# Two row buffers in other places, and a quarter of the merge products moved behind the first head's scores

## The chip, the cores and the metric

One core of one Trainium2 chip. The metric is the device time of one execution in microseconds. The kernel before was run three times. Another execution was profiled, and all rows below come from that one.

## The reference, cut to what matters

Two blocks work on 256 tokens of width 1024, all in float32. The first block (two hybrid layers) and most of the second (modulation, an mLSTM branch `m` and an attention branch `a`) are not touched. The part around the change is the merge of the two branches and the PEER layer behind it:

```python
y   = (sigmoid(g_m) * (m @ w_bm) + sigmoid(g_a) * (a @ w_ba)) @ w_out
x   = x + g1 * y
h   = rms(x) * norm_g * (1 + scale) + shift
# PEER, for each token: 8 heads, each with 16 experts out of 128 * 128
q   = (h @ w_query).reshape(T, 8, 2, 128)
s   = einsum('mhpd,hpnd->mhpn', q, sub_keys)
s1, i1 = top_k(s[:, :, 0], 16); s2, i2 = top_k(s[:, :, 1], 16)
cand   = s1[..., :, None] + s2[..., None, :]
top, pos = top_k(cand, 16)                   # idx: the experts behind pos
w   = softmax(top) * gelu(einsum('hkd,d->hk', expert_u[idx], h))
x   = x + g2 * einsum('hk,hkd->d', w, expert_v[idx])
```

## The kernel before, in words

The 256 tokens are two tiles (t = 0, 1) of 128 partitions. Each engine has a hand-written program, and they meet through semaphores. SyncE loads weights of 2 MB into a ring of three slots, in the order of `loads`; a load waits until the last user of its slot is done (`chunk_last`, L1164).

**PSUM banks.** `job` (L517) hands out banks. Those of kind "rot" go round six banks by count, in the order of TensorE's program, and TensorE waits at `job` until the earlier user of that bank has been freed by the engine that read it:

```python
bank, nth = (n % NBANK, n // NBANK) if kind == "rot" else (NBANK + n % NACC, n // NACC)
...
    pe.wait_ge(bank_free[bank], nth)
```

**The merge.** `branch("bm", mT, half, t)` (L947) forms `m @ w_bm` for one half of the width and one tile: four blocks of 128 columns with four products each (two passes in float32, so 32 instructions). VectorE's `merge(half, t)` (L2145) multiplies it with the gate and so frees the bank (`merge_gate`), then adds it to `mrgT` (`merge_add`, semaphore `mrg`). `out_rows(half, t)` of TensorE (L1028) forms the product with `w_out`, and for half 0 waits for `mrg`; VectorE's `out_rows` (L2149) adds it to x.

**From tile 0 to the first indices.** For tile 0 the order on TensorE is (L1093 to L1114): `bm` of tile 0, its out products, `bm` of tile 1, then `modulated_transposes(0)` (h2, eight transposes at L577), `head_queries(0)`, `head_scores(0)`, `rows_back(0)` (the modulated tile back to rows: two banks, four transposes each), the out products of tile 1, queries and scores of head 1. VectorE's `first_eight` (L2241) takes the best eight of head 0 from the scores and makes eight indices (`idx_first`). The rest of head 0's choice gives the second eight (`idx_ready`). `weigh` (L2297) then does, for each gathered row, a dot product with h2 (L2308) and the small steps around the gelu with ScalarE. ScalarE makes a diagonal matrix of each weight (L1559), and TensorE adds the row's value part to the sums by a product with that diagonal (L1123).

**The gather.** A row is, for one rank of one head, 128 tokens by 2048 numbers (u and v of the expert): 1 MB. There are 2 * 8 * 16 = 256 rows, numbered from 0. GpSimd issues one indirect DMA for each (L2413, the last four at L2417 and L2423). `new_slots` says which of the 18 buffers (`pair`) are new at which row, and otherwise the buffer longest unused is taken again. At row 0 there are nine: 0, 17, the two of the ring slot with `wo2` half 0, 3, 4, 5, and the two (6, 16) in `const`. A first use waits for what `freed_by` names, a later one for `row_used`, which TensorE raises at L1127. Between the rows TensorE also has fillers (`plan`): the queries of the other heads and of tile 1.

**Places.** Buffer 0 is in the first 2048 columns of the arena, where `mT` is. Buffers 3, 4 and 5 are the columns 21648 to 27792. `mrgT` is in the columns 24064 to 26112, so it covers parts of buffers 4 and 5. The gates that the merge reads are in the columns 19968 to 24064.

Of the kernel before, what the change touches and what calls it, by code (L numbers as in the profile page):

```python
# [22 lines left out]
D = 1024  # L23
KC = D // P
S = 256
TT = S // P
# [15 lines left out]
ARENA = 28540  # L42
# [107 lines left out]
def program(nc, a, out):  # L150
# [13 lines left out]
    with ctx:  # L164
# [125 lines left out]
        rows_at = used["a"]  # L290
# [7 lines left out]
        g_rows = [g_diag[:, j * 512:(j + 1) * 512] for j in range(2)]  # L298
        spread_rows = [arena[:, rows_at + j * 512:rows_at + (j + 1) * 512] for j in (0, 1, 2, 3, 4, 7)] + g_rows

        mrgT = arena[:, rows_at:rows_at + 2 * D].rearrange("p (k s) -> p k s", k=KC)
        gates_t = gates.rearrange("p j c -> p (j c)").rearrange("p (n s) -> p n s", n=16)


# [52 lines left out]
        def slots_in(chunk):  # L357

            p = place[chunk][0]
            return {IN_CONST: [6, 16], IN_ARENA: [1, 2]}.get(p, [7 + 2 * p, 8 + 2 * p])  # L360

        LAST_EARLY = 17
        freed_by = {n: ("wo2", 1, 1) for n in [3, 4, 5] + slots_in(("wo2", 0, 1))}
        freed_by.update({n: ("wo2", 0, 1) for n in slots_in(("wo2", 0, 0))})
        freed_by.update({n: ("pq", c, 3, 1) for c in (1, 2, 3) for n in slots_in(("pq", 0, c))})
        freed_by.update({n: ("ps", 1, 3) for n in (13, 14, 15)})
        new_slots = {0: [0, 17] + slots_in(("wo2", 0, 0)) + [3, 4, 5] + slots_in(("wo2", 0, 1)),
                     78: slots_in(("pq", 0, 1)), 95: slots_in(("pq", 0, 2)), 112: slots_in(("pq", 0, 3)), 122: [13, 14, 15]}
        slot_of, use_no, last_user, fresh = [], [], {}, []
        for n in range(ROWS):  # L370
# [145 lines left out]
        def _(pe):  # L516
            def job(name, kind="rot"):  # L517
                n = count[kind]
                count[kind] += 1
                bank, nth = (n % NBANK, n // NBANK) if kind == "rot" else (NBANK + n % NACC, n // NACC)  # L520
                jobs[name] = Done(bank, nth)
                if nth:
                    pe.wait_ge(bank_free[bank], nth)
                return psum[bank]

            def finish(ins, name):
                ins.then_inc(bank_full[jobs[name].bank], 1)
# [416 lines left out]
                if n % 4 == 3:  # L944
                    w_used(("w2", 0, 6 + c), ("gate", n))

            def branch(name, src, half, t):  # L947

                wb = weights(("br", 0, half)).rearrange("p (k c) -> p k c", k=KC)
                k0 = 0 if name == "bm" else 4  # L950
                bank = job((name, half, t))
                for q in range(4):
                    for k in range(4):
                        ins = pe.matmul(bank[:, q * P:(q + 1) * P], wb[:, k0 + k, q * P:(q + 1) * P], src[:, k, t * P:(t + 1) * P],  # L954
                                        start=(k == 0), stop=(k == 3))
                finish(ins, (name, half, t))

            def mlstm_scores(h):
                for t in range(TT):
# [140 lines left out]
            out_rows(1, 0)  # L1100
            taken(pe, ("mT", 1))
            branch("bm", mT, 0, 1)
            branch("bm", mT, 1, 1)
            for half in range(2):
                w_used(("br", 0, half), ("bm", half, 1))
            modulated_transposes(0)
            head_queries(0)
            pe.wait_ge(sem("in_sk"), 16)
            head_scores(0)
            rows_back(0)  # L1110
            out_rows(0, 1)
            out_rows(1, 1)
# [469 lines left out]
        def _(dve):  # L1582
# [580 lines left out]
            rms_begin(sumsq[:, 0:1], 5)  # L2163
            merge(0, 1)
            rms_end(h2, 0)
            merge_gate(1, 1)
            modulated("pT", 0, 1, 3, 0, S)
            merge_add(1, 1)

            def step(ins):  # L2170

# [179 lines left out]
                    link(tt(x3[:, t, c], x3[:, t, c], scaled, ALU.add), "result")  # L2351

            first_eight()
            for part in (3, 4, 5):
                choose(0, part)
            settle()
# [14 lines left out]
        @block.gpsimd  # L2371
        def _(pool):
            asked = [0]

            def root(cols):
                asked[0] += 1
                pool.wait_ge(sem("var_ready"), asked[0])
                pool.tensor_tensor(rstd[:, 0:cols], var[:, 0:cols], half8[:, 0:cols], ALU.pow).then_inc(sem("root_done"), 1)  # L2378

            pool.wait_ge(sem("in_const"), 32)  # L2380
            for cols in (4, 4, 1, 1):
                root(cols)
            root(2)
            pool.wait_ge(sem("root_done"), asked[0])
            pool.dma_start(ctx_scratch.rearrange("o (t p) -> p (o t)", p=P), rstd[:, 0:TT],
                           allow_slow_non_contiguous=True).then_inc(sem("ctx_root_out"), 16)
            pool.dma_start(hT[:, :, 0:S], a["ctxT"]).then_inc(sem("in_ctxT"), 16)
            pool.wait_ge(sem("ctx_root_out"), 16)
            pool.dma_start(ctx_root, ctx_scratch.to_broadcast([P, S])).then_inc(sem("ctx_root"), 16)
            for cols in (4, 4, 1, 1):  # L2390
                root(cols)
            for cols in (1, 1, 8, 8, 8, 4, 4, 1):
                root(cols)

            for head in range(TT * EH):
                if head:
                    pool.wait_ge(sem("idx_ready"), head + 1)
                else:
                    pool.wait_ge(sem("idx_first"), 1)
                for r in range(TOPK):  # L2400
                    at = head * TOPK + r
                    if at == TOPK // 2:
                        pool.wait_ge(sem("idx_ready"), 1)
                    here = slot_of[at]
                    if at == 11:
                        root(1)
                    if use_no[at]:
                        pool.wait_ge(sem("row_used"), max(n for n in range(at) if slot_of[n] == here) + 1)
                    elif here in freed_by:
                        full(pool, freed_by[here])  # L2410
                    s = (head % 2) * TOPK + r
                    if at < APART:
                        pool.indirect_dma_start(out=pair[here], out_offset=None, in_=a["peer_uv"],  # L2413
                                                in_offset=bass.IndirectOffsetOnAxis(ap=idx[:, s:s + 1], axis=0)
                                                ).then_inc(sem(f"row_full{here}"), 16)
                        continue
                    pool.indirect_dma_start(out=u_row[here], out_offset=None, in_=a["peer_uv"],  # L2417
                                            in_offset=bass.IndirectOffsetOnAxis(ap=idx[:, s:s + 1], axis=0)
                                            ).then_inc(sem(f"row_full{here}"), 16)
                    for n in ([at - LEAD] if at < ROWS - 1 else range(at - LEAD, ROWS)):  # L2420
                        if n >= APART:
                            s = n % (2 * TOPK)
                            pool.indirect_dma_start(out=v_row[slot_of[n]], out_offset=None, in_=a["peer_uv"],  # L2423
                                                    in_offset=bass.IndirectOffsetOnAxis(ap=idx[:, s:s + 1], axis=0),
                                                    element_offset=D).then_inc(sem(f"values_full{slot_of[n]}"), 16)
# [82 lines left out]
```

## Time and profile before

| | us |
|---|---|
| median of three runs | 1283.92 |
| lowest and highest | 1282.06, 1284.8 |
| the profiled execution, its own time | 1283.81 |
| its span, first to last instruction | 1281.9 |
| TensorE busy | 1148.2 |
| VectorE busy | 860.2 |
| ScalarE busy | 311.8 |
| GpSimd busy | 338.3 |

The span is 1.9 us less than the execution's own time, for what lies around the instructions. Times in the rows count from the start of the span. A busy share says how long an engine had an instruction, not that the kernel waited for it. The gathers take the second half of the span, from about 618 to 1264 us. In the views, PE is TensorE's products, DVE VectorE, ACT ScalarE, POOL GpSimd, SPq SyncE's queue.

### The profile page before, as it was taken

Reading aid. Unit: us, or ns where it says so; the run is one execution under the profiler, and the core shown is the slowest. Engines: PE = TensorE matmul, PEld = TensorE weight load, DVE = VectorE, ACT = ScalarE, POOL = GpSimd, SP = SyncE. Lnnn points to the kernel's source line nnn. Section 1 sums busy time; section 2 is a strip of 40 time slices with the busy share of each in tenths; the row PEclk is TensorE's granted clock in tenths of the full one; section 3 lists DMA queues with packets and bytes.
Section 4 is the critical chain, followed back from the end, with each engine's and each line's share of the span. In section 5 each row is a group of like instructions: output and inputs, shape, how many; then the busy total and the mean of one; then the engine's idle time right before and its main releaser. Section 6 shows DMA issues by size and latency. Waiting matters only on the chain.

```text
span 1281.9 us, 14904 instructions
## 1 busy us (share of the span) xinstructions
PE 1148.2 (90%) x5224; PEld 705.8 (55%) x5224; DVE 860.2 (67%) x2305; ACT 311.8 (24%) x1005; POOL 338.3 (26%) x285
## 2 busy tenths in 40 slices
PE   8999999999999999999999889899786877777777
PEld 5876758867855678887656454445232323222222
DVE  1747745275545687873788777778778777777655
ACT  0115300234211133330232222222222222222222
POOL 0000000000001000000434544556644554555430
PEclk9999999899999999999999999999999999999999
DMA  8771156842343567533899999999999999999994
GB/s 333 312 263 67 66 197 241 285 148 100 125 197 123 218 209 270 208 145 128 329 425 424 425 424 426 424 423 424 424 423 422 424 423 425 423 423 423 424 424 197
DMA packets 54825, 391.25 MB, mean 305 GB/s; under 512 B 8120, under 2 KB 10680, under 8 KB 15840
## 3 DMA queue, kind: packets, MB, share of 16 engines
q0 software_dynamic: 37792, 269.63, 50.7%
q1 hardware_dynamic: 16960, 120.68, 25.1%
q8 instruction: 41, 0.67, 0.2%
q14 instruction: 32, 0.26, 0.1%
HBM read 389.22 MB, written 1.07 MB: 304 GB/s over the span
## 4 chain that ended last, share of the span: by engine, by line
PE 53%; DMA 34%; DVE 9%; ACT 2%; issue 1%; POOL 0%; SPq 0%; DVEq 0%; ACTq 0%; POOLq 0%
DMA wring<-peer_uv_in,arena 16%; PE bank L548 16%; PE bank L542 13%; PE bank L1123 9%; DMA arena<-peer_uv_in,arena 7%; DMA const<-peer_uv_in,arena 5%; DMA hT<-peer_uv_in,arena 5%; PE bank L954 2%; PE bank L1034 2%; PE bank L577 2%; DVE arena L1592 1%; PE bank L614 1%; PE bank L600 1%; PE bank L770 1%; DVE arena L1600 1%
## 5 line engine op out<-in xcount | busy, mean ns | idle before, releaser
L1123 PE MATMUL bank<-arena 128*128 128x512 f32 x460 | 217.8, 609 | 48.1 <-ACT arena L1559 48.0
L548 PE MATMUL bank<-hT,wring 128*128 128x256 f32 (+1 forms) x1344 | 245.0, 341 | 0.8 <-ACT arena L1345 0.8
L548 PEld LDWEIGHTS bank<-hT,wring 128*128 128x128 f32 x1344 | 216.3, 191 | 34.6 <-issue 13.7
L1123 PE MATMUL bank<-wring,arena 128*128 128x512 f32 x340 | 163.1, 614 | 38.4 <-ACT arena L1559 38.4
L2413 POOL DMA_INDIRECT arena<-peer_uv_in,arena x114 | 140.5, 1232 | 156.5 <-PE bank L1123 129.1
L2308 DVE CUSTOM_DVE_ANT_0 arena<-arena 128x1024 f32<-128x1024 f32 x115 | 140.3, 1222 | 52.4 <-DMA arena<-peer_uv_in,arena 52.3
L1123 PEld LDWEIGHTS bank<-arena 128*128 128x128 f32 x460 | 84.0, 192 | 163.6 <-issue 86.3
L2378 POOL TENSOR_TENSOR small<-small,const 128x1 f32<-128x1 f32 (+3 forms) x18 | 16.2, 899 | 576.9 <-DVEq L1604 260.3
L2308 DVE CUSTOM_DVE_ANT_0 wring<-wring,arena 128x1024 f32<-128x1024 f32 x85 | 103.8, 1223 | 43.7 <-DMA wring<-peer_uv_in,arena 43.6
L1123 PEld LDWEIGHTS bank<-wring,arena 128*128 128x128 f32 x340 | 62.5, 193 | 127.7 <-ACT arena L1559 63.9
L2413 POOL DMA_INDIRECT wring<-peer_uv_in,arena x84 | 104.8, 1248 | 93.2 <-PE bank L1123 85.5
L1235 ACT ACTIVATE arena<-bank 128x512 f32<-128x512 f32 (+4 forms) x147 | 63.6, 453 | 240.9 <-PE bank L548 110.3
L1559 ACT ACTIVATE arena<-const,arena 128x128 f32<-128x128 f32 x256 | 88.9, 394 | 114.1 <-DVE arena L1600 111.2
L1551 ACT ACTIVATE arena<-arena 128x2 f32<-128x2 f32 x129 | 26.2, 203 | 315.4 <-DVE arena L2308 315.2
L542 PE MATMUL bank<-wring,hT 128*128 128x512 f32 (+2 forms) x288 | 100.4, 505 | 0.6 <-DVE arena L1592 0.6
L1123 PE MATMUL bank<-const,arena 128*128 128x512 f32 x160 | 74.6, 601 | 16.5 <-ACT arena L1559 16.5
L1600 DVE SCALAR_TENSOR_TENSOR arena<-arena 128x2 f32<-128x2 f32 (+6 forms) x300 | 58.7, 200 | 27.5 <-ACT arena L1551 11.9
L542 PEld LDWEIGHTS bank<-wring,hT 128*128 128x128 f32 x288 | 53.9, 190 | 41.2 <-issue 35.6
L1592 DVE TENSOR_TENSOR arena<-arena 128x2 f32<-128x2 f32 (+5 forms) x203 | 54.1, 273 | 13.3 <-ACT small L1235 7.1
L2308 DVE CUSTOM_DVE_ANT_0 const<-const,arena 128x1024 f32<-128x1024 f32 x40 | 48.7, 1222 | 18.6 <-DMA const<-peer_uv_in,arena 18.6
L1123 PEld LDWEIGHTS bank<-const,arena 128*128 128x128 f32 x160 | 28.8, 190 | 56.0 <-issue 28.5
L1653 DVE CUSTOM_DVE_ANT_0 wring<-wring,arena 128x1024 f32<-128x1024 f32 x48 | 57.4, 1223 | 1.9 <-DMA wring<-ada_in 1.1
(240 smaller groups left out, 1356.0 us busy)
## 6 DMA issues: line engine op xcount, KB each, us to landing
wring<-w_in SPq DMA_DIRECT2D x22, 2048.0 KB, 9.5
wring<-ada_in SPq DMA_DIRECT2D x12, 2048.0 KB, 8.3
wring<-wo_in SPq DMA_DIRECT2D x5, 2048.0 KB, 7.9
wring<-cmp_in SPq DMA_DIRECT2D x2, 2048.0 KB, 7.7
wring<-br_in SPq DMA_DIRECT2D x2, 2048.0 KB, 8.9
arena<-pq_in SPq DMA_DIRECT2D x2, 2048.0 KB, 10.0
wring<-pq_in SPq DMA_DIRECT2D x2, 2048.0 KB, 8.9
wring<-w1b_in SPq DMA_DIRECT2D x2, 1120.0 KB, 7.1
```

The costliest lines, as they stand in the source:

```text
L542: ins = pe.matmul(bank[:, 0:cols], lhs[k], w[:, k, 0:cols], start=(k == 0), stop=(k == n - 1))
L548: ins = pe.matmul(bank[:, at:at + n_tok], w[:, k, col:col + P], rhs[:, k, :], start=(k == 0), stop=(k == KC - 1))
L577: ins = pe.transpose(bank[0:cols, j * P:j * P + rows_in], blk, ident[0:rows_in, 0:rows_in])
L1123: ins = pe.matmul(sums_of[half][:, :], diag[:, at % NDIAG, :], v_row[slot_of[at]][:, half * 512:(half + 1) * 512], start=(n == 0), stop=(n ...
L1235: return act.activation(dst, src, ACT.Copy, scale=scale)
L1551: act.activation(g_sq[:, two], dots[:, col:col + size], ACT.Square, scale=GELU_SQ).then_inc(sem("gelu_sq"), 1)
L1559: act.activation(diag[:, (at + r) % NDIAG, :], ident, ACT.Copy, scale=wcur[:, w:w + 1]).then_inc(sem("diag_ready"), 1)
L1592: return dve.tensor_tensor(o, p, q, op)
L1600: return dve.scalar_tensor_tensor(o, p, s, q, op0, op1)
L1653: ins = dve.tensor_tensor_reduce(out=out_, in0=w[:, b], in1=cond[2 if n >= 6 else j], scale=1.0, scalar=0.0, op0=ALU.mult, op1=ALU.add, ac ...
L2308: dve.tensor_tensor_reduce(out=u_row[slot_r], in0=u_row[slot_r], in1=h2[:, t, :], scale=1.0, scalar=0.0, op0=ALU.mult, op1=ALU.add, accum_ ...
L2413: pool.indirect_dma_start(out=pair[here], out_offset=None, in_=a["peer_uv"], in_offset=bass.IndirectOffsetOnAxis(ap=idx[:, s:s + 1], axis= ...
```

## The change

Two buffers get other places in the order, `mrgT` moves to the end of the arena, and the last two of the four column blocks of `bm` for half 1, tile 1 go behind `head_scores(0)`:

```diff
-        mrgT = arena[:, rows_at:rows_at + 2 * D].rearrange("p (k s) -> p k s", k=KC)
+        mrgT = arena[:, ARENA - 2 * D:ARENA].rearrange("p (k s) -> p k s", k=KC)
...
-        freed_by = {n: ("wo2", 1, 1) for n in [3, 4, 5] + slots_in(("wo2", 0, 1))}
+        freed_by = {n: ("wo2", 1, 1) for n in [5] + slots_in(("wo2", 0, 1))}
         freed_by.update({n: ("wo2", 0, 1) for n in slots_in(("wo2", 0, 0))})
+        freed_by[0] = ("bm", 1, 1)
...
-        new_slots = {0: [0, 17] + slots_in(("wo2", 0, 0)) + [3, 4, 5] + slots_in(("wo2", 0, 1)),
+        new_slots = {0: [17, 0, 3, 4] + slots_in(("wo2", 0, 0)) + [5] + slots_in(("wo2", 0, 1)),
...
-            def branch(name, src, half, t):
+            def branch(name, src, half, t, parts=range(4)):
...
-                bank = job((name, half, t))
-                for q in range(4):
+                if 0 in parts:
+                    job((name, half, t))
+                bank = psum[jobs[(name, half, t)].bank]
+                for q in parts:
...
-                finish(ins, (name, half, t))
+                if 3 in parts:
+                    finish(ins, (name, half, t))
...
             branch("bm", mT, 0, 1)
-            branch("bm", mT, 1, 1)
-            for half in range(2):
-                w_used(("br", 0, half), ("bm", half, 1))
+            branch("bm", mT, 1, 1, (0, 1))
+            w_used(("br", 0, 0), ("bm", 0, 1))
             modulated_transposes(0)
             head_queries(0)
             pe.wait_ge(sem("in_sk"), 16)
             head_scores(0)
+            branch("bm", mT, 1, 1, (2, 3))
+            w_used(("br", 0, 1), ("bm", 1, 1))
             rows_back(0)
             out_rows(0, 1)
             out_rows(1, 1)
...
             rms_end(h2, 0)
-            merge_gate(1, 1)
             modulated("pT", 0, 1, 3, 0, S)
-            merge_add(1, 1)
...
             first_eight()
+            merge(1, 1)
             for part in (3, 4, 5):
                 choose(0, part)
...
                     elif here in freed_by:
                         full(pool, freed_by[here])
+                    elif here in (3, 4):
+                        pool.wait_ge(sem("mrg"), 2 * TT)
```

`mrgT` now takes the columns 26492 to 28540, so of the buffers it covers only a part of 5. Buffer 3 still lies over gates that the last merge reads.

## Rows read from the trace of the kernel before

**Rows 1.** The page's slices: DMA rate in 40 equal parts of the span
```profile
GB/s 333 312 263 67 66 197 241 285 148 100 125 197 123 218 209 270 208 145 128 329 425 424 425 424 426 424 423 424 424 423 422 424 423 425 423 423 423 424 424 197
```

**Rows 2.** The chain that ended last, near the end: start, length, what
```profile
1228.25 35.64 DMA wring<-peer_uv_in,arena
```

**Rows 3.** GpSimd's timeline, rows 0, 2, 4, 17, 33: start, length, line, idle before
```profile
618.53 1.07 POOL L2413 DMA_INDIRECT arena<-peer_uv_in,arena  x1 [14.35 <-DVE arena L1600]
...
621.88 0.94 POOL L2413 DMA_INDIRECT wring<-peer_uv_in,arena  x1 [1.02 <-PE bank L1034]
...
628.74 0.95 POOL L2413 DMA_INDIRECT arena<-peer_uv_in,arena  x1 [4.58 <-PE bank L1034]
...
659.54 0.98 POOL L2413 DMA_INDIRECT const<-peer_uv_in,arena  x1 [1.72 <-PE bank L1123]
...
699.55 1.50 POOL L2413 DMA_INDIRECT arena<-peer_uv_in,arena  x1 [2.06 <-PE bank L1123]
```

**Rows 4.** Gathers of L2413, issue to landing: rows 0-1, 2-3, 4-5, 16-18, 33-34
```profile
DMA to landing us min/median/max: 5.7/6.7/7.7
...
DMA to landing us min/median/max: 8.2/8.9/9.5
...
DMA to landing us min/median/max: 8.4/9.0/9.5
...
DMA to landing us min/median/max: 9.6/10.1/10.6
...
DMA to landing us min/median/max: 9.7/10.0/10.3
```

**Rows 5.** Windows: length, then PE, PEld, DVE, ACT, POOL busy, PEclk, DMA share, GB/s
```profile
660.00:680.00 20.00, 20.00 (x84) 11.82 (x83) 16.45 (x61) 8.22 (x29) 8.82 (x9) 1.00 1.01 425
...
632.00:634.00 2.00, 1.53 (x8) 1.01 (x8) 1.70 (x5) 1.01 (x3) 1.70 (x2) 1.00 1.06 320
```

**Rows 6.** TensorE's timeline from `bm` of tile 1 to the first value products
```profile
600.36 7.31 PE L954 MATMUL bank<-arena,wring 128*128 128x128 f32 x64
607.50 1.04 PE L577 MATMUL bank<-const,arena 128*128 128x128 f32 x8
...
613.70 1.04 PE L577 MATMUL bank<-const,hT 128*128 128x128 f32 x8
614.57 7.03 PE L1034 MATMUL bank<-wring,arena 128*128 128x512 f32 x16
...
633.06 3.60 PE L1123 MATMUL bank<-arena 128*128 128x512 f32 x8
```

**Rows 7.** VectorE's timeline: h2, the first eight, and rows 2 to 5
```profile
605.58 0.75 DVE L1596 TENSOR_SCALAR arena<-x,small 128x1024 f32<-128x1024 f32 x1
...
614.43 0.29 DVE L2249 MAX8 arena<-arena 128x8 f32<-128x128 f32 x1 [3.88 <-ACTq L1535]
...
618.49 0.27 DVE L2262 MATCH_REPLACE8 arena<-arena 128x128 f32<-128x128 f32 x1
...
635.04 0.16 DVE L1600 SCALAR_TENSOR_TENSOR arena<-arena 128x2 f32<-128x2 f32 x1 [1.00 <-ACT arena L1551]
...
639.56 1.23 DVE L2308 CUSTOM_DVE_ANT_0 arena<-arena 128x1024 f32<-128x1024 f32 x1 [0.86 <-DMA arena<-peer_uv_in,arena]
```

**Rows 8.** SyncE's queue: the two loads of query weights c=1 and c=2
```profile
604.12 3.90 SPq L1174 DMA_DIRECT2D wring<-pq_in  x2
```

**Rows 9.** TensorE's timeline behind three idle stretches, and a window behind the second
```profile
722.21 3.70 PE L1123 MATMUL bank<-const,arena 128*128 128x512 f32 x8 [3.01 <-ACT arena L1559]
...
948.87 3.68 PE L1123 MATMUL bank<-arena 128*128 128x512 f32 x4 [2.14 <-ACT arena L1559]
952.38 1.88 PE L1123 MATMUL bank<-wring,arena 128*128 128x512 f32 x4
...
990.99 3.78 PE L1123 MATMUL bank<-hT,arena 128*128 128x512 f32 x4 [3.70 <-ACT arena L1559]
...
991.00:992.00 1.00, 1.00 (x1) 0.49 (x2) 1.00 (x3) 0.23 (x1) 0.00 (x0) 0.50 1.02 422
```

## The prediction

> **What bounds the kernel now.** I read the slices of the page first, then the chain at the end, then each engine's timeline around the change, then DMA landings. The DMA rate stands at 422 to 426 GB/s from the twenty-first slice to the last but one [rows 1]: 256 gathered rows of 1 MB at about 2.5 us each. The chain that ends last is, near the end, one 35.64 us wait for a gather and then a tail of matmuls [rows 2]. So a microsecond counts only if the row stream gains or loses it. It can lose it in two ways: by starting late, or by running dry because a row buffer comes free too late. A landing line is enough to follow that stream. Row 17 is issued at 659.54 and lands 9.6 us later, at 669.1; row 33 is issued at 699.55 and lands 9.7 us later, at 709.25 [rows 3, 4]. That is 2.51 us a row with the transfers saturated. In the same stretch TensorE is busy 20.00 of 20 us [rows 5], and row n is issued when TensorE has used row n-9: nine buffers are in turn, and GpSimd's idle time ends on L1123 [rows 3]. TensorE and DMA run at almost the same pace here, and the queue's depth at the start of the stretch is the only cushion between them.
>
> **The head start.** The product `bm` of half 1, tile 1 is half of the 7.31 us at 600.36 [rows 6], 3.65 us; two of its four column blocks, 1.83 us, move behind the first scores. The transposes need h2, which VectorE finishes at 605.58 + 0.75 = 606.33 [rows 7], so they start at about 606.4 instead of 607.50 [rows 6]: 1.1 us earlier, not 1.8. VectorE's gate product of (1,1) also leaves the place in front of the modulation; that ended just as the transposes did, so it gives nothing more. All down to the first index moves by 1.1 us: the first MAX8 from 614.43 to 613.3, the end of `first_eight` (618.49 + 0.27 = 618.76) to 617.7 [rows 7], the first gather from 618.53 to 617.4 [rows 3].
>
> **Buffers.** Row 1 (buffer 0) waits for `bm` (1,1), done at 614.4, so for nothing. Rows 2 and 3 now take buffers 3 and 4 and wait for the last merge, at 619.1: just behind row 1's issue. Four rows are therefore queued by 622.3. In the kernel before, the third waited to 621.88 and row 4 to 628.74 for out products [rows 3].
>
> **The load behind `br`.** The query weights c=2 (2 MB) take the place of `br` half 1, so SyncE issues them only after `bm` (1,1): 614.5 instead of right behind the first of the pair at 604.12 [rows 8]. 2.1 MB at 425 GB/s [rows 5] is 4.9 us, at 615.8 to 620.7, the first part in idle time and the rest against rows 0 and 1. This takes back most of the 1.1 us; those rows still land before their dot products at 626 and later. The first query product of c=2 stands behind row 13, far off.
>
> **A wait that the diff does not name.** Rotating PSUM banks are handed out by count, six of them. After `bm` (1,1) come two for `pT`, one for `pq0`, one for `ps0`, and two for `h2`: the second of `h2` is the sixth, the same bank. The bank of (1,1) is now freed by VectorE's gate product, and that stands behind the whole of `first_eight`. TensorE: scores end at 612.6, blocks 2 and 3 of `bm` take 1.83 us to 614.4, the first half of the back transposes (1.04/2 [rows 6]) ends at 614.9. Then it waits till VectorE has done 617.7 + 0.7 = 618.4. Second half to 618.86; `mrg` 4 at 619.1 comes in time for k=4. So out products begin at 618.86 instead of 614.57 and all of TensorE behind them is **4.3 us later** (the two take some 6.9 us each as before [rows 6]): row 4 is issued at 626.2 and row 6 at 633.0, head 1's queries begin at 632.6, and the first value product moves from 633.06 to 637.35 [rows 6].
>
> **What the stall does to the clock.** TensorE idles for 618.4 - 614.9 = 3.5 us. Of thirteen idle stretches of 2.1 us and more behind 640, four were followed by the lower of the two levels (granted clock 0.50, 1.2 instead of 2.4 GHz). The nearest in length, 3.70 us, was one of them: four 512-column products took 3.78 us where such four take 1.88 [rows 9], and with the next group about 3.0 us were lost. The three others were 2.1 us long and lost 1.8 (3.68 against 1.88 for four [rows 9]). Two of 3.0 and 3.1 us kept the clock (the first stands before 722.21, and eight products behind it took 3.70 [rows 9]). I take a fall, by the nearest row, and for its price 1.8 us, the value of three in four; ends 0 and 3.0. The page TensorE: Matmul & The Clock Gate of the Trainium skill, Part 1, says that idle time drops the clock to half and that sustained work brings it back, and that where the change falls varies between runs; the trace agrees (0.50 in the stretch shown [rows 9]). By that rule alone the fall would be sure and the sum would be the one with a fall.
>
> **VectorE and ScalarE.** The merge inserts 1.4 us in front of the second eight indices (624.2 becomes 624.5): row 8 needs them only at about 636. VectorE then waits for the out products. In the trace, VectorE idles 1.00 us at 635.04 for ScalarE [rows 7], which is held by the head-1 copies that TensorE feeds; so this point takes the whole 4.3. Next, row 5's dot product was ready at 638.70 but waited 0.86 for its transfer till 639.56 [rows 7]; that wait now vanishes (row 5 lands near 637.5), leaving 4.29 - 0.86 = **3.4 us** late. From there to 652 VectorE is all but full, and from 652 to 719 TensorE is. Nothing gives the 3.4 us back there. With the clock it is 3.4 + 1.8 = 5.2 us.
>
> **The sum.** Issues of rows 15 to 34 move by 5.2 us. The shortest time from issue to landing was 9.7 at row 33; how short can it be before transfers run dry? Bounds: row 0, alone, 5.7 us; row 1, 7.7; row 4, behind an almost empty queue, 8.4 [rows 4], and there the rate fell to 320 GB/s [rows 5] and its landing (628.74 + 8.4 = 637.1) came 4.5 us behind row 3's (623.1 + 9.5 = 632.6 [rows 4]), 2.0 more than a row takes; above, 9.6, which cost nothing. I take 8.0, between rows 1 and 4, since both were issued into a short queue as here. Row 33: 699.55 + 5.2 + 8.0, plus 0.56 as its issue took 1.50 instead of 0.94 [rows 3], = 713.3, against 709.25: **+4.1 us**. Row 17: 659.54 + 5.2 + 8.0 = 672.7 against 669.1, +3.6, the same loss begun. Afterwards the fourth query load (4.9 us) refills the queue, and landings take 13 us and more, so the rest goes on shifted. The tail behind the last row keeps its length. Profiled execution: span 1281.9, own time 1283.81 [the table]; 1283.8 + 4.1 = **1287.9 us**. The median of the runs, 1283.92, is 0.1 above that execution; its spread of 2.7 us says that less than 0.2% (2.6 us) cannot be told from nothing.
>
> The DMA: Bandwidth & Descriptors page of the Trainium skill, in its table of where the fixed time goes, gives about 2.0 us beside bytes at 436 GB/s: an estimate of 4.4 us for a row, and of 5.4 with the issue. Row 0's 5.7 is near that. By it a short queue would cost nothing and the sum would be that of the rival with a harmless short queue.
>
> **Rivals.**
> - *The clock holds.* Then 3.4 + 8.0 + 0.56 + 699.55 - 709.25 = +2.3: 1286.1. For it: two stretches of 3.0 us that kept it; against: the one of 3.7. Chance 0.17.
> - *The longer fall* (3.0 us): +5.3, 1289.1. Chance 0.15.
> - *A short queue is harmless* (5.7 from issue to landing): with a fall 699.55 + 5.2 + 5.7 + 0.56 - 709.25 = +1.8: 1285.6. For it: row 0; against: the 320 GB/s at row 4. Chance 0.15.
> - *Not slower: no bank stall.* If the bank is free (a count that I have wrong, or the merge done in time), TensorE is 1 us late at most (the 1.83 moved less 1.1, and a little for `mrg` 4), the cushion of rows 15 to 34 (9.6 less 8.0) holds it, and what is left is the start: transfers begin about 0.2 us earlier in effect, and most of the 2.0 us hole before row 4 is filled by rows 2 to 5: -1.5, 1282.3, at most -2.2. It decides from a stall under about 1.5 us on. Against it: the count in the code. Chance 0.10.
> - The forecast 0.40; 0.03 for nothing of these.
>
> **How the numbers follow.** Slower by over 0.2% (above 1286.5): nearly all of the forecast, the longer fall, and a little of the two middle rivals for a longer price from issue to landing: 0.60. Within 0.2%: the clock holds, the harmless queue, most of no stall: 0.33. Faster: 0.07. The range from 1284.6 to 1289.8 holds the forecast, both clock rivals and the harmless queue, 0.87 less their own edges; left out are the gain and an upper bound of 9.6 with a long fall (+6.9).
>
> **What would show it.** First MAX8 at 613.3, first gather at 617.4. A TensorE idle stretch of 3.5 us between two groups of four back transposes (L577), released by VectorE's gate product; out products from about 618.9, wholly or partly at 0.50. The first value product at 637 to 639. Between 655 and 710, landings 7 to 8.5 us after their issue, and windows under 420 GB/s. I am wrong if TensorE shows no stall there, or if the rate stays at 424 through that stretch with a late TensorE.

## The result, and the profile after

Over 20 runs of each the changed kernel took a median of 1285.36 us (lowest and highest 1280.65 and 1289.14) and the kernel before 1281.62 us (1279.01 to 1286.06). The ratio is 1.002, with a 95% interval of 1.0011 to 1.0029: slower by 2.6 us, 1.4 to 3.7. The direction, the order of events and the stall came as forecast; the size did not. The forecast was 1287.9 us, 4.1 above the profiled execution of before. Measured are +2.6 by the ratio, +3.74 by the difference of the medians and +2.2 between the two profiled executions. So 0.4 to 1.9 us are left to explain, and below each term is asked what it was really worth. The profiled execution has a span of 1284.2 us and an own time of 1285.97.

One caution on comparing two traces. The product `bm` of tile 1, with nothing changed ahead of it, starts anywhere from 596.8 to 601.1 us in the fourteen executions profiled in this study (600.36 before, 600.58 after). Lateness is therefore always taken from that start, called the anchor: row 37's dot product is at 728.01 after and 724.09 before, so it is (728.01 - 600.58) - (724.09 - 600.36) = 3.70 us late.

TensorE's timeline of the changed kernel, from `bm` of tile 1 to the first value products (start, busy, line, tile; in brackets the idle time ahead and who ended it), which answers to [rows 6]:
```profile
600.58 5.52 PE L957 MATMUL bank<-arena,wring 128*128 128x128 f32 x48
606.61 1.09 PE L578 MATMUL bank<-const,arena 128*128 128x128 f32 x8 [0.51 <-DVE arena L1601]
...
612.94 1.95 PE L957 MATMUL bank<-arena,wring 128*128 128x128 f32 x16
614.72 0.60 PE L578 MATMUL bank<-const,hT 128*128 128x128 f32 x4
618.58 1.11 PE L578 MATMUL bank<-const,hT 128*128 128x128 f32 x4 [3.25 <-DVE arena L1605]
619.48 8.02 PE L1038 MATMUL bank<-wring,arena 128*128 128x512 f32 x16
627.34 7.03 PE L1038 MATMUL bank<-const,arena 128*128 128x512 f32 x16
...
639.17 3.60 PE L1128 MATMUL bank<-arena 128*128 128x512 f32 x8
```
The eight back transposes are now two groups of four, with an idle stretch of 3.25 us between them that VectorE's gate product (L1605) ends. The out products start at 619.48, not 614.57, and the first eight (sixteen records: each of these products shows as two) take 8.02 us where they took 7.03.

VectorE, same stretch, and the two dot products by which the row stream is read (rows 37 and 251, which wait for their transfer), answering to [rows 7]:
```profile
613.60 0.29 DVE L2252 MAX8 arena<-arena 128x8 f32<-128x128 f32 x1 [4.42 <-ACTq L1540]
...
617.65 0.28 DVE L2265 MATCH_REPLACE8 arena<-arena 128x128 f32<-128x128 f32 x1
617.84 0.68 DVE L1605 SCALAR_TENSOR_TENSOR arena<-arena,bank 128x512 f32<-128x512 f32 x1
618.55 0.69 DVE L1597 TENSOR_TENSOR arena<-arena 128x512 f32<-128x512 f32 x1
...
641.14 0.16 DVE L1605 SCALAR_TENSOR_TENSOR arena<-arena 128x2 f32<-128x2 f32 x1 [2.66 <-ACT arena L1556]
...
728.01 1.22 DVE L2311 CUSTOM_DVE_ANT_0 arena<-arena 128x1024 f32<-128x1024 f32 x1 [1.25 <-DMA arena<-peer_uv_in,arena]
...
1266.27 1.22 DVE L2311 CUSTOM_DVE_ANT_0 wring<-wring,arena 128x1024 f32<-128x1024 f32 x1 [1.27 <-DMA wring<-peer_uv_in,arena]
```
The gate product that frees the bank begins only when the last instruction of `first_eight` is done. VectorE later idles 2.66 us where it idled 1.00.

The same two dot products in the kernel before:
```profile
724.09 1.23 DVE L2308 CUSTOM_DVE_ANT_0 arena<-arena 128x1024 f32<-128x1024 f32 x1 [1.23 <-DMA arena<-peer_uv_in,arena]
...
1263.91 1.23 DVE L2308 CUSTOM_DVE_ANT_0 wring<-wring,arena 128x1024 f32<-128x1024 f32 x1 [1.21 <-DMA wring<-peer_uv_in,arena]
```

GpSimd in the changed kernel: the gathers of rows 0, 4, 6, 17 and 33 (issue, length, what it waited for), answering to [rows 3]:
```profile
617.69 1.07 POOL L2419 DMA_INDIRECT arena<-peer_uv_in,arena  x1 [13.29 <-DVE arena L1605]
...
627.78 0.93 POOL L2419 DMA_INDIRECT wring<-peer_uv_in,arena  x1 [5.21 <-PE bank L1038]
634.64 0.94 POOL L2419 DMA_INDIRECT arena<-peer_uv_in,arena  x1 [4.69 <-PE bank L1038]
...
664.90 0.98 POOL L2419 DMA_INDIRECT const<-peer_uv_in,arena  x1 [1.72 <-PE bank L1128]
...
704.91 1.50 POOL L2419 DMA_INDIRECT arena<-peer_uv_in,arena  x1 [2.06 <-PE bank L1128]
```
Rows 17 and 33 are issued 5.36 us later on the clock of the trace, 5.1 against the anchor. Windows (length; PE, PEld, DVE, ACT, POOL busy; granted clock; DMA share; GB/s), answering to [rows 5, 9]:
```profile
618.00:620.00 2.00, 1.42 (x5) 1.25 (x6) 1.90 (x6) 0.27 (x1) 1.70 (x2) 0.51 1.02 434
620.00:622.00 2.00, 2.00 (x4) 0.86 (x3) 1.90 (x10) 0.33 (x1) 1.39 (x3) 0.63 0.95 406
622.00:624.00 2.00, 2.00 (x6) 0.85 (x5) 1.86 (x9) 0.40 (x2) 0.56 (x1) 1.00 1.00 422
...
660.00:680.00 20.00, 20.00 (x83) 11.81 (x82) 15.58 (x55) 8.11 (x27) 9.29 (x9) 1.00 0.97 381
```
The clock is granted at half (1.2 of 2.4 GHz) behind the stall and is back within some 3 us. From 660 to 680 the transfers run at 381 GB/s where they ran at 425. The page's slices of the DMA rate, answering to [rows 1]:
```profile
GB/s 335 319 252 67 66 196 243 281 153 96 124 196 130 214 213 270 199 154 129 335 377 419 415 424 424 424 424 424 423 422 424 424 422 424 423 423 423 423 424 229
```
The twenty-first to twenty-third slices, 425, 424 and 425 before, are 377, 419 and 415. That is the row stream running thin in the stretch named; behind it the slices are those of before.

The last gathers, in windows of the kernel before and then of the changed kernel (columns as above), answering to [rows 2]:
```profile
1266.00:1268.00 2.00, 1.50 (x4) 0.78 (x5) 2.00 (x4) 0.69 (x2) 0.00 (x0) 1.00 0.07 27
1268.00:1270.00 2.00, 2.00 (x6) 0.65 (x4) 1.62 (x6) 1.10 (x4) 0.00 (x0) 1.00 0.07 27
...
1270.00:1272.00 2.00, 2.00 (x6) 0.76 (x5) 1.62 (x6) 0.87 (x4) 0.00 (x0) 1.00 0.07 27
```
A DMA share of 0.07 is about one of the core's 16 DMA engines. For the last microseconds of the stream one engine works alone, while the others have nothing left to do. This matters for the size of the effect and is taken up below.

### The profile page after: what moved, and what is told of

It reads as the page before. It is cut to its first block, busy times and chain, and to the rows that moved or that the text cites. A ratio compares the mean times of both kernels' runs of the same rounds, so it can differ in the third digit from the quotient of the medians.

```text
span 1284.2 us, 14904 instructions
## 1 busy us (share of the span) xinstructions
PE 1157.5 (90%) x5224; PEld 710.7 (55%) x5224; DVE 859.7 (67%) x2305; ACT 312.0 (24%) x1005; POOL 330.0 (26%) x285
## 4 chain that ended last, share of the span: by engine, by line
PE 52%; DMA 33%; DVE 10%; ACT 2%; issue 2%; POOL 0%; SPq 0%; DVEq 0%; ACTq 0%
PE bank L549 15%; PE bank L543 13%; DMA arena<-peer_uv_in,arena 12%; PE bank L1128 10%; DMA const<-peer_uv_in,arena 8%; DMA wring<-peer_uv_in,arena 7%; DMA hT<-peer_uv_in,arena 5%; PE bank L1038 2%; PE bank L957 2%; PE bank L578 2%; DVE arena L1597 2%; PE bank L615 1%; PE bank L601 1%; PE bank L771 1%; DMA wring<-w_in 1%
## 5 line engine op out<-in xcount | busy, mean ns | idle before, releaser
L1128 PE MATMUL bank<-arena 128*128 128x512 f32 x464 | 221.6, 614 | 46.1 <-ACT arena L1564 45.8
L2419 POOL DMA_INDIRECT wring<-peer_uv_in,arena x84 | 98.3, 1171 | 99.9 <-PE bank L1128 87.1
L1605 DVE SCALAR_TENSOR_TENSOR arena<-arena 128x2 f32<-128x2 f32 (+6 forms) x300 | 58.9, 200 | 29.3 <-ACT arena L1556 13.9
```

The source lines that it names most:

```text
L1128: ins = pe.matmul(sums_of[half][:, :], diag[:, at % NDIAG, :], v_row[slot_of[at]][:, half * 512:(half + 1) * 512], start=(n == 0), stop=(n ...
L1605: return dve.scalar_tensor_tensor(o, p, s, q, op0, op1)
```

## The experiments

There were twelve runs: eight kernels of their own, and four repeats. `before` here means the kernel before run beside them on the same chip. The extra products that some contain are read by nothing.

**own_bank.** The changed kernel, with the product (1,1) in the accumulating bank, so that no rotating bank waits for it.
```diff
-                    job((name, half, t))
+                    job((name, half, t), "acc" if (name, half, t) == ("bm", 1, 1) else "rot")
```


> The change as it is, but bm of half 1, tile 1 gets a bank of the other kind (acc), so that the second half of the back transposes finds its bank free. Theory S (the bank stall, and the lower clock behind it, make the time): no idle stretch between the two groups of four back transposes, the first value product at 633.5 to 634.5 instead of 639.2, the clock at 1.00 there, and 0 to 2 us less than the kernel before (ratio 0.9985 to 1.000). Rival L (the load of query weights c=2 that now runs against the first rows, and the merge put before the second eight indices, make it): the ratio stays at 1.002, since both are still there.

Measured: 0.9987 (0.997 to 1.0003), 1282.46 against 1283.16 us. TensorE's timeline, where the stall was:
```profile
615.15 1.04 PE L578 MATMUL bank<-const,hT 128*128 128x128 f32 x8
616.02 7.41 PE L1038 MATMUL bank<-wring,arena 128*128 128x512 f32 x16
```
The eight transposes are one group again, with no idle time, and the clock stays at 1.00. The loss is gone: between this kernel and the change one bank makes 0.0033 of the time, 4.2 us (with both intervals, 1.8 to 6.6). Against the kernel before, this one cannot be told from equal. This settles that the wait for the bank makes the kernel slower, but not which part of it costs what.

**buffers_only.** The kernel before, with only the new homes and order of the row buffers.
```diff
-        mrgT = arena[:, rows_at:rows_at + 2 * D]...
+        mrgT = arena[:, ARENA - 2 * D:ARENA]...
-        freed_by = {n: ("wo2", 1, 1) for n in [3, 4, 5] + slots_in(("wo2", 0, 1))}
+        freed_by = {n: ("wo2", 1, 1) for n in [5] + slots_in(("wo2", 0, 1))}
+        freed_by[0] = ("bm", 1, 1)
-        new_slots = {0: [0, 17] + slots_in(("wo2", 0, 0)) + [3, 4, 5] + ...
+        new_slots = {0: [17, 0, 3, 4] + slots_in(("wo2", 0, 0)) + [5] + ...
+                    elif here in (3, 4):
+                        pool.wait_ge(sem("mrg"), 2 * TT)
```


> The kernel before with the new places of mrgT and of the row buffers alone. bm and the merge stay where they were. Theory S: rows 2 and 3 issue at 621 and 622.3, rows 4 and 5 at 621.9 to 625 (out product 0,1 as before), so the 4.5 us between the landings of rows 3 and 4 go down to 2.5; 1 to 2 us less than before (0.9985 to 0.9992). Rival L: the start is not what limits, 0 (0.9995 to 1.0005).

Measured: 0.998 (0.9965 to 0.9995), 1279.67 against 1283.16. It is faster than both kernels, by 2.6 us against before where 1 to 2 were expected. The six gathers of this execution go out at 614.99, 616.36, 617.63, 618.87, 620.12 and 621.37, without a hole; the anchor is 3.5 us early in it.

**split_only.** The changed kernel with the old buffers: only the moved quarter is left.
```diff
-        new_slots = {0: [17, 0, 3, 4] + slots_in(("wo2", 0, 0)) + [5] + ...
+        new_slots = {0: [0, 17] + slots_in(("wo2", 0, 0)) + [3, 4, 5] + ...
-                    elif here in (3, 4):
-                        pool.wait_ge(sem("mrg"), 2 * TT)
```
(with `mrgT` and `freed_by` of 3 and 4 back as they were)

> The change without its new buffer places: bm of half 1, tile 1 split, and the merge behind the first eight. Theory S: the same stall of 3.3 to 3.6 us between the back transposes, a fall of the clock, the first value product at 637.5 to 639.5, and +2 to +5 us against before (1.0015 to 1.004), at least as slow as the change, since row 4 waits for the late out product half 1 besides. Rival L: about the same, 1.002: this run does not part them, it parts both from a fault of the new buffer places (then 1.000).

Measured: 1.0035 (1.0019 to 1.0052), 1288.29 against 1283.16. The stall is 3.25 us, the eight out products behind it take 9.60 us, and the third row's gather waits 9.27 us, to 629.41. So the two parts have opposite signs, -2.6 and +4.5 us, and their sum, +1.9, is the change's +2.6 within its interval.

**kept_busy.** The changed kernel, with four 512-column products in the stall, into a bank that nobody needs: the lateness stays, the idle time goes.
```diff
+                    if (t, half) == (0, 1):
+                        taken(pe, ("mo", 0))
+                        for _ in range(4):
+                            pe.matmul(psum[NBANK][:, :], ident, hT[:, 0:2, 0:S], start=True, stop=True)
                     transposes(("h2", t, half), ...)
```


> The change with four products of 128x512 into a bank that nothing uses, put between the two halves of the back transposes (about 3.4 us, the length of the stall); nothing reads them. The stall's length stays, the idle stretch doesn't. Theory S with its clock part: granted clock 1.00 from 614 to 640, first value product at 637.5 to 638.2 instead of 639.2, and 1 to 1.5 us less than the change (1.0008 to 1.0015 against before). Rival (the clock's fall costs nothing, the stall alone does): 1.002 as the change, though the clock holds.

Measured: 1.0009 (0.9995 to 1.0023), 1284.87 against 1283.16. TensorE:
```profile
612.28 3.60 PE L1084 MATMUL bank<-hT,const 128*128 128x512 f32 x8
615.71 0.65 PE L578 MATMUL bank<-const,hT 128*128 128x128 f32 x4
616.20 7.03 PE L1038 MATMUL bank<-wring,arena 128*128 128x512 f32 x16
```
Out products start 616.20 - 597.69 = 18.5 us behind the anchor, against 14.2 before: 4.3 us late, as in the change, but at a full clock and in 7.03 us. The four extra products are the eight records of L1084. The gap to the change is 0.0011 or 1.4 us, but the two intervals (0.0014 and 0.0009 either side) leave anything from -0.7 to +3.5. By times alone it is not shown that the fall of the clock costs anything; the traces show TensorE and the rows behind it later with the fall (the table below).

**stall_only.** The kernel before, with only a wait of TensorE for the end of `first_eight` ahead of the second four transposes.
```diff
+                    if (t, half) == (0, 1):
+                        pe.wait_ge(sem("late"), 1)
...
             first_eight()
+            dve.sem_inc(sem("late"), 1)
```


> The kernel before, in which TensorE waits ahead of the second group of four back transposes until VectorE has issued the last operation of the first eight (a semaphore of its own), and nothing else is changed. Theory S: an idle stretch of 4 to 4.7 us, a fall of the clock behind it, row 13's dot product 5 to 7 us later against the start of bm of tile 1, and 3.5 to 5.5 us more (1.0027 to 1.0043): the stall alone gives more than the whole change did. Rival L (load and merge make it): under 1 us, since the row stream has slack.

Measured: 1.0035 (1.0019 to 1.005), 1288.93 against 1283.06. TensorE:
```profile
617.82 1.12 PE L577 MATMUL bank<-const,hT 128*128 128x128 f32 x4 [3.86 <-DVEq L2356]
618.73 9.27 PE L1034 MATMUL bank<-wring,arena 128*128 128x512 f32 x16
```
The stall is 3.86 us here, a little short of the 4 to 4.7 expected. A stall put into a kernel that has nothing else of the change costs what split_only costs. Nothing else of the change is needed to explain that it is slower.

**late_load.** buffers_only, with the load of query weights c=2 held back until the first scores.
```diff
+                if chunk == ("pq", 0, 2):
+                    full(sp, ("ps0", 0))
```


> The new buffer places alone, with the load of query weights c=2 held until the first scores are done, as the change does it by way of bm; nothing else. Theory S: the load takes back most of the change's head start, 0.5 to 1.5 us more than the new places alone (0.9985 to 0.9992 against before). Rival L: it carries the loss, 2.5 us and more over the new places alone (1.000 or over).

Measured: 0.9983 (0.9972 to 0.9994), 1281.97 against 1283.06, where buffers_only has 0.998. The difference is 0.4 us, and the two intervals leave -2 to +2.8. So no cost of the late load is seen. The run's own interval excludes rival L's 1.000 or over; the 0.5 to 1.5 us expected are not excluded. In the traces its last rows are no later than those of buffers_only (-2.32 and -1.75 in the table below).

**late_3 and late_6.** own_bank, with three or six 512-column products behind the back transposes: TensorE is made late by a measured dose, without idle time.
```diff
             rows_back(0)
+            taken(pe, ("mo", 1))
+            for _ in range(3):
+                pe.matmul(psum[NBANK + 1][:, :], ident, hT[:, 0:2, 0:S], start=True, stop=True)
```


> The change with the bank of its own and three products of 128x512 behind the back transposes that nothing reads: TensorE 2.6 us later than in that kernel, always busy. The price of lateness. Theory S: value products about 2.3 to 2.6 us later than with the bank of its own, and the rows from 37 on 1 to 2 us later, not the full 2.6, as the row stream still has some cushion (0.9995 to 1.0005 against before). Rival (short queue harmless, 5.7 us from issue to landing): 0, the ratio stays at 0.9987.

> The same with six products, 5.2 us. Theory S: value products about 5 us later than with the bank of its own, the cushion is gone and each further microsecond costs one: rows from 37 on 3.5 to 4.5 us later than with the bank of its own, 1.0015 to 1.0025 against before. Rival (harmless): 1 to 1.5 us over the bank of its own.

The dose of late_3 in TensorE's timeline; late_6 has the same row with x12 and 5.32 us:
```profile
611.87 2.74 PE L1118 MATMUL bank<-hT,const 128*128 128x512 f32 x6
```

Measured: late_3 0.9989 (0.9977 to 1.0001), 1280.96 against 1283.06; late_6 1.0016 (1.0002 to 1.003), 1285.26. late_6 came as expected. The time of late_3 did not: its ratio is that of own_bank, as the rival said, while in its trace the rows are later than in own_bank by 1.76 us at row 37 and by 2.52 at row 251, as theory S said and more. The intervals of the two ratios leave room for both. Together with own_bank, kept_busy and the change the two make a scale of lateness (the table below).

**change_again_1, change_again_2, before_again_1, before_again_2.** Both kernels unchanged, two more profiled executions of each, to see what differs between executions of one kernel.

> The changed kernel once more, for another profiled execution. In the first, rows 37 on came 3.7 us late (against the start of bm of tile 1) and the last rows only 2.1, because two delays of 1.0 us that the kernel before shows at rows 64 and 86 were not there. If that belongs to the changed kernel, they are missing here too and the last rows are about 2.1 late; if it is chance of one execution, they come at rows 64 and 86 or so and the last rows are 3 to 4 us late.

> The kernel before once more. If the delays of 1.0 us near rows 45, 64 and 86 belong to it, they are here again; if they are chance, some are missing, and the last rows come 1 us earlier for each against the start of bm of tile 1.

> As change_again_1, a third profiled execution of the changed kernel: the same two outcomes.

> As before_again_1, a third profiled execution of the kernel before: the same two outcomes.

Measured: 1289.21 and 1285.12 us for the change, 1283.21 and 1280.93 for the kernel before. The stall of the first, and two windows behind it (columns as above):
```profile
618.98 1.11 PE L578 MATMUL bank<-const,hT 128*128 128x128 f32 x4 [3.25 <-DVE arena L1605]
619.89 9.53 PE L1038 MATMUL bank<-wring,arena 128*128 128x512 f32 x16
```
```profile
620.00:622.00 2.00, 2.00 (x4) 0.89 (x4) 1.90 (x11) 0.60 (x1) 1.42 (x2) 0.50 0.96 410
622.00:624.00 2.00, 2.00 (x3) 0.66 (x2) 1.83 (x9) 0.40 (x2) 0.93 (x1) 0.50 0.97 410
```
The stall is the same 3.25 us; the fall behind it lasts on through 622 to 624, where the first profile has 1.00. The same eight products take 9.53 us here (9.35 in the other), against 8.02.

The table gathers the executions. Each number under a row is how late the start of the dot product of that row is against the profiled execution of before, both from the anchor. Row 13's dot product follows TensorE; rows 37, 109 and 251 wait for their transfers. The two columns "bytes" ask the gathers' queue itself: how late the end of the data packet is with which it has moved 38 MB (all rows to 37) and 252 MB (to 251).

| kernel | row 13 | row 37 | row 109 | row 251 | bytes 37 | bytes 251 | ratio |
|---|---|---|---|---|---|---|---|
| change | 5.13 | 3.70 | 2.18 | 2.14 | 4.50 | 4.46 | 1.002 |
| change_again_1 | 6.70 | 4.97 | 4.06 | 3.97 | 5.93 | 5.84 | |
| change_again_2 | 6.49 | 5.18 | 5.15 | 5.01 | 5.82 | 5.75 | |
| own_bank | 0.67 | -0.28 | -1.96 | -2.02 | -0.07 | -0.12 | 0.9987 |
| late_3 | 2.64 | 1.48 | 0.58 | 0.50 | 2.22 | 2.14 | 0.9989 |
| kept_busy | 3.77 | 2.23 | 1.21 | 1.17 | 3.14 | 3.11 | 1.0009 |
| late_6 | 5.42 | 3.86 | 2.53 | 2.43 | 4.78 | 4.77 | 1.0016 |
| buffers_only | -0.44 | -1.16 | -1.58 | -1.75 | -1.13 | -1.22 | 0.998 |
| late_load | -0.74 | -1.11 | -2.09 | -2.32 | -1.34 | -1.43 | 0.9983 |
| split_only | 6.72 | 5.67 | 5.68 | 5.79 | 6.11 | 6.08 | 1.0035 |
| stall_only | 6.23 | 6.38 | 6.38 | 6.47 | 5.99 | 6.01 | 1.0035 |
| before_again_1 | -0.48 | -1.24 | -1.26 | -1.17 | -1.05 | -1.04 | |
| before_again_2 | 0.35 | -0.22 | -0.23 | -0.20 | -0.28 | -0.32 | |

Four things are to be seen. First, from own_bank to late_3 row 13 rises by 1.97 us and row 37 by 1.76, from late_3 to late_6 by 2.78 and 2.38: nearly one for one, so there is hardly a cushion for TensorE's lateness from own_bank on. Second, between rows 109 and 251, some 350 us of the span, no dot product moves by more than 0.23. Third, between rows 37 and 109 the dot products of the kernels with the old buffer places move by 0.02 at most (split_only, stall_only, both of before), and those of the nine executions with the new places win 0.03 to 1.7 us, which the forecast did not have. Fourth, the bytes win nothing in any kernel: between 38 and 252 MB their lateness changes by 0.1 us at most.

## Why the forecast had the sign and not the size

The step that failed is "so the rest goes on shifted. The tail behind the last row keeps its length". The bytes did go on shifted (4.50 us late at row 37, 4.46 at row 251), but the landings, for which the kernel waits, did not: 3.70 late at row 37 and 2.14 at row 251. Beside it the clock's price and the time from issue to landing were mis-sized, and the reference stood high. Term by term:

**The head start** (1.1 us forecast). The transposes of h2 begin at 606.61 - 600.58 = 6.03 us behind the anchor, against 7.14: 1.1 us. The first MAX8 is at 613.60 (613.3 forecast), the first gather at 617.69 (617.4). Right.

**Buffers.** Rows 2 and 3 are issued at 620.39 and 621.63, right behind row 1, as forecast. What I had too small is what this is worth: the rival without a stall had -1.5 us for it and own_bank gives 0.9987, -1.7 with an interval from -3.8 to +0.4; the buffers alone give -2.6.

**The load behind `br`** was said to take back most of the head start. Tried alone it took nothing that is seen: 0.9983 with it, 0.998 without, with intervals that still allow a cost of up to 2.8 us. By bytes its stream is not later than that of buffers_only (-1.34 and -1.13 at row 37), though 4.9 us of transfers stand at its front. The step has no term of its own in the sum.

**The bank stall.** Forecast: 3.5 us idle, TensorE 4.3 late, released by the gate product. Measured: 3.25 idle, and the out products start (619.48 - 600.58) - (614.57 - 600.36) = 4.7 us late, of which 0.5 is the lower clock in the transposes: 4.2. Right to 0.1 us. own_bank takes it out and stall_only puts it in alone: the stall is the cause of the slower time.

**The clock.** I took 1.8 us between ends 0 and 3.0. It fell in all five executions profiled with the stall. In the change's own profile it cost 8.02 - 7.03 = 1.0 in the out products and 0.5 in the transposes, some 1.4 in all; in change_again_1 it was 2.5 + 0.5 = 3.0, in change_again_2 2.8, in split_only 3.0, in stall_only 2.7. So 1.8 lies between what the executions show, and the longer fall's 3.0 is the commoner; the same kernel shows a short and a long one. The effect on the time is 1.4 us by kept_busy, not clear of noise. The fall was right, one number for it was not.

**3.4 us late on VectorE.** kept_busy, which has the lateness and no fall, is 3.77 late at row 13. The wait that vanishes before row 5 is there, but gives back 0.68 (4.50 late at row 4, 3.82 at row 5) and not 0.86. The change is 5.13 late against 5.2 forecast. That the two agree is luck: 0.4 too little for the stall and 0.4 too much for the clock cancel, and the two repeats are 6.70 and 6.49 late.

**Issue to landing, 8.0 us.** This term is a little off in size. Row 37's lateness is row 13's, plus 0.56, plus the shortest time from issue to landing, less the 9.7 of before. In the change 3.70 = 5.13 + 0.56 + f - 9.7 gives f = 7.7; change_again_1 gives 7.4, change_again_2 7.8, late_6 and kept_busy 7.6 and late_3 8.0. (The trace of the change lists no landings for these gathers, so they are read from the dot products that wait for them. In kept_busy and late_6 one of the 1.0 us steps told of below falls just behind row 37, so their value may be too low by up to that.) So it was about 7.6 instead of 8.0: +3.7 at this point instead of +4.1. The harmless queue (5.7) is out. By bytes, row 33 is 4.3 us late (complete 6.9 us after its issue, 7.7 before, with the issue 5.1 late). By the estimate of 4.4 us for a row, and 5.4 with its issue, from the Trainium skill, DMA: Bandwidth & Descriptors, row 37 would have been at least 2 us earlier than it was. That estimate is for a transfer by itself, and row 0 alone is near it (5.7); for a gather with others still ahead of it in a short queue the trace has 7.4 to 8.0 us, and the measurement decides.

**"The rest goes on shifted", the step that failed.** In the change's execution, 1.5 us of the 3.7 come back between rows 37 and 109; in the two others of it 0.9 and 0.03; in the six kernels with the new places 0.4 to 1.7. In the old places it is true to 0.1 us (stall_only: 6.38, 6.38, 6.47). What comes back does so in single steps. In all three executions of before, the spacing of the dot products that wait for transfers is 1.0 us too long at rows 45, 64 and 86 or 87. In the change's profile the steps of rows 64 and 86 are missing and others stand at rows 43 (0.4) and 55 (1.0). One of its repeats has both steps again, the other that of row 87 alone, so a missing step is not a fixed trait of the changed kernel. From row 108 on the steps are the same again and nothing moves any more.

The packets show what these steps are. They are not pauses of the stream: across the steps of rows 64 and 86 in the kernel before, the transfers go on at 414 to 438 GB/s in every window of 2 us. Every gather ends with sixteen packets of 4 bytes. For rows 0, 5 and 17 of the kernel before, the last of the sixteen ends 0.3 to 0.5 us ahead of the landing: a row has landed when its last sixteenth has. In the kernel before, a dot product that waits for its transfer starts 2.0 us behind the end of the queue's bytes at row 37 and 10.1 us at row 251, and each step adds to this. At the very end the last six of the 4-byte packets come one at a time, 1.25 us apart (1267.2 to 1273.5), at a DMA share of 0.07: one DMA engine of 16 has fallen behind, and it ends the gathers. (The packets do not name their engine; that it is the same one in every step is an inference.) In the change's profile the same distance goes from 1.2 us at row 37 to 7.8 at row 251 (8.2 and 9.3 in its repeats; 9.9 and 10.2 in those of before), and the last packet ends at 1275.7. So the stream's bytes lost 4.5 us and the engine that ends last only 2.2. Why it falls behind less in the change stays open: no run holds it still.

**The sum.** With the terms as measured, +3.7 at row 37 for a fall of 1.4, less 1.1 (the mean of what the nine executions with new buffer places win between rows 37 and 251), is +2.6; with a fall of 3.0 it is +4.2. That this meets the ratio is no proof, since single executions win from 0.2 to 1.7. Three profiled executions of each kernel end 4.2 us apart (2.14, 3.97 and 5.01 against 0, -1.17 and -0.20), the medians of the 20 runs 3.7, and the ratio says 2.6, 1.4 to 3.7. The forecast's +4.1 lies at the upper edge of all this. Its reference also stood high: the median of three runs shown was 1283.92 and that of 20 is 1281.62, so 1287.9 was 2.3 us too high for that alone; of the 2.5 us between 1287.9 and the measured 1285.36 that is nearly all, and that the terms of the change add so little to it is luck.

**The rivals.** The clock holds: no, it fell, five times of five. The longer fall: yes in four of five executions (two of the changed kernel's three), though not in the one compared first. The short queue harmless: no, 377 GB/s in a slice that had 425. No bank stall: no for the change, and own_bank is that rival made, where it gave -1.7 (-3.8 to +0.4) against -1.5.

## What to carry to other kernels

Where banks are handed out by count, the time that a bank is held is part of any move: before a group of products goes behind others, count forward to the next user of its bank, and ask what the engine that frees it does first. Here that count was six allocations, and it cost 4.2 us: from a kernel level with before or slightly faster (own_bank) to one 2.6 us slower. Judge two halves of one change apart when they have nothing to do with each other (the buffers alone have the lowest ratio of the study, 0.998). Line up two traces at a point ahead of the change, since here the same code started up to 4.3 us apart. And when a stream of transfers ends the kernel, ask its packets which part of it ends last: here a delay of the bytes and a delay of the last landing were different numbers.

## What was not expected of the hardware

- One and the same idle stretch, 3.25 us in the same kernel, was followed by a clock of 0.50 that cost 1.4 us in one execution and 2.8 and 3.0 in two others (8.02, 9.35 and 9.53 us for the same eight products). With the stretch filled by products of no use the clock stayed at 1.00 in the execution profiled.
- One of the 16 DMA engines fell behind the rest while all were busy, in steps of 0.7 to 1.0 us about every twenty rows (before: rows 45, 64, 86, 108, 130, then 148, 169, 190, 212 and 238), and worked alone at 27 GB/s for the last microseconds. From row 108 on these steps sit on the same rows in both kernels. In the profile of before, a packet of 8 KB of an instruction queue (q14) starts 1.8 to 3.6 us ahead of each dot product of the list from row 64 on; the ten other such packets in the stretch have no step so close behind them. That this packet causes the step was not tried, and the cause is open.
- The stream becomes thin well before it is empty. A row issued 5.1 us late was 3.7 late at its landing, and the rate in that stretch was 381 GB/s, not near zero.
